# Who computes the low part of a weight tile in the SSD phase: VectorE alone, or VectorE and Pool in turn

## The chip, the cores and the metric

One Trainium2 chip, one core of it. The metric is the device time of one execution in microseconds, here the median of three runs. Engines are named as in the profile: PE (TensorE), PEld (its weight loads), ACT (ScalarE), DVE (VectorE), POOL (GpSimd), SP (SyncE, which issues the DMAs).

## What is computed

Two decoder layers on 512 prompt tokens and 8 samples of 4 tokens, in float32. Layer 0 is a dilated sliding-window attention, layer 1 a Mamba-2 SSD mixer. The change lies in the SSD mixer alone:

```
z, xbc, dt_raw = split_sizes(u @ w_in, SSD_SPLITS)
xbc, conv_new = causal_conv(xbc, conv0, conv_w, conv_b)
xbc = jax.nn.silu(xbc)
...
y, h_new = ssd_scan(xs, dt, a, bm, cm, h0g)
y = y + d_skip * xs
y = y * jax.nn.silu(z)
yg = yg * lax.rsqrt(jnp.mean(yg * yg, axis=-1, keepdims=True) + NORM_EPS)
return y @ w_out, h_new, conv_new
```

The scan runs over chunks of 128 tokens, for 4 head groups of 8 heads.

## The kernel before

The program has five parts in a row: a norm phase, the attention phase, a mix phase (output product, norm, residual), the SSD phase (`ssd_phase`) and a second mix phase. All use 544 token columns (512 prompt and 32 sample tokens).

**Weight tiles.** Every large product is made as three products of float32r halves: a weight tile `w` (128 x 1024) is split into a high part `whi`, a rounded copy by ACT (L2012), and a low part `wlo = w - whi`, a subtraction (L2259). The activations are split likewise into `uhi` and `ulo`. PE then makes 48 matmuls of 272 columns for one tile (L1860): `uhi,whi`, `ulo,whi`, `uhi,wlo` for 8 slices of the contraction and two halves of the columns. The three buffers `w`, `whi`, `wlo` are rings of two slots (`PAIR` = 2); tile i uses slot i % 2.

**Tiles of the SSD phase.** There are 48 (`SSD_TILES`): 24 of kind C (x, B and C columns, six for each head group), 16 of kind Z (the gate), and 8 of kind O (tiles 40 to 47, the first half of the output product). Tiles 0 and 1 are split before the phase. Behind product i follow: ACT copies the product out of PSUM, makes `whi` of tile i + 2, and VectorE its `wlo`. The `wlo` of tiles 2 to 48 are made in this phase, 47 in all.

**What sets the order.** `ssd_events` writes one list (`SSD_EVENTS`) of items with slot numbers by hand; four slots are one weight tile. All engines walk the same list in the same order, and each issues its own share of an item, so a wait in front of one item holds back everything behind it on that engine. The items that matter here (e is the head group, k the chunk, the number in brackets):

- `E` i: end of tile i. ACT copies it out; POOL copies `past` and `tails` for C tiles (L2450, L2461, L2462); SP waits for the low part of tile i + 2 and loads tile i + 4.
- `WL` i + 2: low part of tile i + 2, right behind `E` i.
- `TAP`: three convolution steps per C tile on DVE (L2269), both inputs in SBUF.
- `SOFT`: the softplus of dt, a chain of small DVE operations (L2233 to L2254), once.
- `SG` k: 8 DVE operations that set up the decay matrix of a chunk (L2336); ACT then takes exponentials. `WT` k: the decay matrix times C B (DVE, L2362).
- `XE` k: `x_end`, on POOL (L2488), read by the state product `ST` k on PE (L1977). `HS` k and `YA` k: scaling of the sample states and adding to y, on POOL (L2504, L2496).
- `OS`: a PE product (L1966) behind `OC`, an ACT copy (L2201) that stands behind the exponentials of `SG` 2 and `SG` 3.
- `ZA` e: three POOL additions (L2508, L2509, L2511) of the squares of gated y. `SUM` e: two PE products (L1991) that read the sum; DVE makes `var` of it (L2427, L2429).
- `YH` k: DVE makes the low part of slice k of y for the O tiles (L2292).

**What waits for the low part.** The semaphore `wlo_ready` counts finished low parts. PE waits for it ahead of a tile's first matmul, SP ahead of the load two tiles on. Here are the lines; the last two are VectorE's:

```
pe.wait_ge(wlo_ready, i + 1)
sp.wait_ge(wlo_ready, i + PAIR + 1)
dve.wait_ge(whi_ready, i + 1)
dve.tensor_tensor(wlo[:, r], w[:, r], whi[:, r].bitcast(F32), ALU.subtract).then_inc(wlo_ready, 1)
```

In the attention phase POOL makes all low parts (L1385); in the SSD and mix phases VectorE does.

Of the kernel before, what the change touches and what calls it, by code (L numbers as in the profile page):

```python
# [8 lines left out]
F32 = mybir.dt.float32  # L9
F32R = mybir.dt.float32r  # L10
ALU = mybir.AluOpType
# [17 lines left out]
PAIR = 2  # L29
# [1519 lines left out]
def ssd_phase(nc, uhi, ulo, ident, ring_w, held_sb, w_in_dram, w_out, tables, params, states, y_dram, p_out, s_out_dram, scratch):  # L1549

    w, whi, wlo = ring_w
# [7 lines left out]
    with ExitStack() as ctx:  # L1559
# [59 lines left out]
        s = m.sem  # L1619
        held_back = s("held_back")  # L1620
        wd_in, consts_in, w_in = s("wd_in"), s("consts_in"), [s(f"w_in{r}") for r in range(PAIR)]
        whi_ready, wlo_ready, proj_ready = s("whi_ready"), s("wlo_ready"), s("proj_ready")
        full = [s(f"full{b}") for b in range(BANKS)]
        setup, setup_act, setup_pe = s("setup"), s("setup_act"), s("setup_pe")
        dt_f_ready, nw_ready, acs_ready, acs_f_ready, shifted = \
# [43 lines left out]
        def conv_index(i):  # L1669

            return sum(1 for kind, _, _ in SSD_TILES[:i] if kind == "C")
# [41 lines left out]
        def _(sp):  # L1713
            def load_w(i):
                sp.dma_start(w[:, i % PAIR].rearrange("p (k n) -> p k n", k=KD), ssd_tile(w_in_dram, w_out, i)) \
                    .then_inc(w_in[i % PAIR], 16)
# [33 lines left out]
            for _, item, e in SSD_EVENTS:  # L1750
                what = item[0]
                if what == "E":
                    i = item[1]
                    if i + 2 * PAIR < NRING:
                        sp.wait_ge(wlo_ready, i + PAIR + 1)
                        load_w(i + 2 * PAIR)
                elif what == "PAR" and e + 1 < NG:
                    sp.wait_ge(par_ready, e + 1)
# [6 lines left out]
                elif what == "BN":  # L1765

                    g, k = e + 1, item[1]
# [76 lines left out]
        def _(pe):  # L1844
# [3 lines left out]
            def project(i, q):  # L1848

                r = i % PAIR  # L1850
                if q == 0:
                    pe.wait_ge(wlo_ready, i + 1)
                    if i >= PAIR:
                        pe.wait_ge(*slot_free(i - PAIR))
                for kk in range(KD // 4 * q, KD // 4 * (q + 1)):
                    if i == NIN:
                        pe.wait_ge(part_lo, kk + 1)
                    for a, b in ((whi, uhi), (whi, ulo), (wlo, uhi)):
                        for h in range(2):
                            last = pe.matmul(proj[:, r, h, 0:HALF], a[:, r, kk * P:(kk + 1) * P],  # L1860
                                             b[:, kk, h * HALF:(h + 1) * HALF],
                                             start=(kk == 0 and a is whi and b is uhi),
                                             stop=(kk == KD - 1 and a is wlo))
                    if kk < KD - 1 and i in (NIN - 1, NTILES - 1):
                        last.then_inc(used, 1)
                if q == 3:
                    last.then_inc(proj_ready, 1)
# [350 lines left out]
        def _(dve):  # L2218
# [37 lines left out]
            def w_low(i):  # L2256
                r = i % PAIR
                dve.wait_ge(whi_ready, i + 1)
                dve.tensor_tensor(wlo[:, r], w[:, r], whi[:, r].bitcast(F32), ALU.subtract).then_inc(wlo_ready, 1)  # L2259

            def tap(i, k):
                _, e, t = SSD_TILES[i]
# [7 lines left out]
                                         scalar=par[:, e % 2, t, NB * PRE + k:NB * PRE + k + 1],  # L2270
                                         in1=x, op0=ALU.mult, op1=ALU.add).then_inc(conv_ready, 1)

            dve.sem_inc(wlo_ready, PAIR)
            dve.memset(raw[:, :, :], 0.0).then_inc(zeroed, 1)
            dve.memset(decay[:, 0], 0.0).then_inc(zeroed, 1)
            then(dve.memset(c_own[:, :], 0.0))
# [4 lines left out]
            for _, item, e in SSD_EVENTS:  # L2281
                what = item[0]
                k = item[1] if len(item) > 1 else None
                if what == "WL":
                    w_low(k)
                elif what == "TAP":
                    tap(k, item[2])
                elif what == "SOFT":
# [31 lines left out]
                elif what == "SG":  # L2320
                    n, c = 5 * e + k, CHUNKS[k]
                    r = ROWS[c]
# [45 lines left out]
                elif what == "YD":  # L2368
                    n, c = 5 * e + k, CHUNKS[k]
                    r = ROWS[c]  # L2370
# [70 lines left out]
        def _(pool):  # L2441
# [11 lines left out]
            def keep_tail(i):  # L2453
                _, e, t = SSD_TILES[i]
                n = conv_index(i)
                if t == 0 and e >= 2:
# [5 lines left out]
                pool.tensor_copy(tails[:, e % 2, t, PRE:TAIL].rearrange("p (n k) -> p n k", n=NB), runs[:, :, NT:NT + PRE]) \  # L2462
                    .then_inc(tail_ready, 1)

            for _, item, e in SSD_EVENTS:
                what = item[0]
                k = item[1] if len(item) > 1 else None
                if what == "E":
                    if SSD_TILES[k][0] == "C":
                        past(k)  # L2470
                    if SSD_TILES[k][0] == "C":
# [1 line left out]
                elif what == "XE":  # L2473
                    n, r = 5 * e + k, ROWS[CHUNKS[k]]
# [154 lines left out]
```

## Time and profile before

| | |
|---|---|
| median of three runs | 1431.95 us (1427.76 to 1433.5) |
| the profiled execution, time | 1431.52 us |
| the profiled execution, span from first to last instruction | 1429.7 us |
| mean granted TensorE clock | 0.97 |
| PE busy over the span | 1336.1 us, 93% |
| DVE busy | 781.6 us, 55% |
| ACT busy | 641.8 us, 45% |
| POOL busy | 467.8 us, 33% |
| SSD phase, first to last product | 902.7 to 1361.0 us of the span |

The span is the profiled execution without what lies around it, 1.8 us. Busy shares are averages over the five parts. What counts in the SSD phase is in which places PE stands still, and which wait ended last there.

### The profile page before, as it was taken

What the parts mean: (1) busy time and instruction counts of PE and PEld (TensorE: products, weight loads), DVE (VectorE), ACT (ScalarE), POOL (GpSimd) and SP (SyncE); (2) the same over time, 40 slices, a digit from 0 to 9 for tenths busy, and PEclk for the clock granted to TensorE, in tenths of its full rate; (3) what the DMA queues carried; (4) which work ended last, traced back from release to release, by engine and by line L of the source; (5) the groups of instructions that cost most, each with busy time, mean ns of one, the idle gap of its engine ahead of it and who ended that gap; (6) DMA issues with size and microseconds to landing.
All of it is one profiled execution on the core that took longest, in us unless ns stands there. A gap on an engine that the chain in (4) does not pass through costs nothing. (4 is left out here: it accounts for less than half of the span.)

```text
span 1429.7 us, 29707 instructions
## 1 busy us (share of the span) xinstructions
PE 1336.1 (93%) x11026; PEld 1284.0 (90%) x11026; DVE 781.6 (55%) x1493; ACT 641.8 (45%) x1425; POOL 467.8 (33%) x399
## 2 busy tenths in 40 slices
PE   5999999999999999999999896899999988989996
PEld 5999999999899999999999895798888978878996
DVE  4454435454345444355453136577979678686444
ACT  4333433343334334343344334465676655654332
POOL 0555422454324543235522212003334144142011
PEclk9999999999999999999999998899999999999998
DMA  5574333743335633357422252534545626523251
GB/s 183 147 208 120 85 105 98 219 125 99 89 101 159 170 99 92 94 175 226 104 72 77 76 181 88 139 86 126 161 115 156 197 63 199 185 73 105 83 160 70
DMA packets 313415, 182.62 MB, mean 128 GB/s; under 512 B 75232, under 2 KB 302256, under 8 KB 312880
## 3 DMA queue, kind: packets, MB, share of 16 engines
q1 hardware_dynamic: 313264, 180.64, 44.4%
q8 instruction: 91, 1.49, 0.4%
q14 instruction: 60, 0.49, 0.1%
HBM read 155.01 MB, written 46.41 MB: 141 GB/s over the span
## 5 line engine op out<-in xcount | busy, mean ns | idle before, releaser
L1385 POOL TENSOR_TENSOR wlo<-w,whi 128x1024 fp32r<-128x1024 f32 x95 | 228.3, 2403 | 473.6 <-ACT whi L1043 473.6
L892 PE MATMUL at_proj<-uhi,whi 128*128 128x272 f32 x1536 | 334.8, 299 | 7.1 <-PEq L2527 2.5
L892 PE MATMUL at_proj<-uhi,wlo 128*128 128x272 f32 x1536 | 319.3, 289 | 0.0
L892 PE MATMUL at_proj<-ulo,whi 128*128 128x272 f32 x1536 | 318.7, 289 | 0.0
L1043 ACT ACTIVATE whi<-w 128x1024 fp32r<-128x1024 f32 x95 | 100.7, 1060 | 352.8 <-PE at_proj L892 325.5
L892 PEld LDWEIGHTS at_proj<-uhi,whi 128*128 128x128 f32 x1536 | 240.9, 190 | 9.8 <-issue 5.9
L892 PEld LDWEIGHTS at_proj<-ulo,whi 128*128 128x128 f32 x1536 | 243.2, 190 | 0.0
L892 PEld LDWEIGHTS at_proj<-uhi,wlo 128*128 128x128 f32 x1536 | 241.9, 190 | 0.0
L1860 PE MATMUL sd_proj<-uhi,whi 128*128 128x272 f32 x768 | 173.6, 308 | 7.9 <-DVE ulo L2292 3.3
L1860 PE MATMUL sd_proj<-uhi,wlo 128*128 128x272 f32 x768 | 163.6, 295 | 0.0
L1860 PE MATMUL sd_proj<-ulo,whi 128*128 128x272 f32 x768 | 163.4, 295 | 0.0
L1860 PEld LDWEIGHTS sd_proj<-uhi,whi 128*128 128x128 f32 x768 | 126.2, 196 | 18.4 <-issue 7.2
L1187 DVE TENSOR_TENSOR at_straight<-at_proj,at_cos 128x544 f32<-128x544 f32 x60 | 43.4, 724 | 165.9 <-PE at_proj L892 139.5
L1860 PEld LDWEIGHTS sd_proj<-ulo,whi 128*128 128x128 f32 x768 | 125.6, 196 | 0.0
L1860 PEld LDWEIGHTS sd_proj<-uhi,wlo 128*128 128x128 f32 x768 | 125.0, 196 | 0.0
L2259 DVE TENSOR_TENSOR wlo<-w,whi 128x1024 fp32r<-128x1024 f32 x47 | 60.3, 1284 | 50.5 <-ACT whi L2012 50.5
L1053 ACT ACTIVATE at_probs<-at_probs,at_neg_top 128x128 f32<-128x128 f32 (+1 forms) x192 | 79.5, 415 | 2.1 <-ACT yg L1085 0.8
L1060 ACT ACTIVATE at_probs_t<-at_small 128x512 f32<-128x512 f32 x64 | 36.5, 570 | 74.2 <-PE at_small L902 73.8
L1212 DVE TENSOR_TENSOR at_probs<-at_small,at_masks 128x512 f32<-128x512 f32 x32 | 22.1, 691 | 85.1 <-PE at_small L928 84.3
L2269 DVE SCALAR_TENSOR_TENSOR sd_conv<-raw,sd_par,sd_conv 128x568 f32<-128x568 f32 x72 | 64.0, 889 | 0.9
L1002 PE MATMUL at_out_t<-at_probs_t,at_v_rows 128*128 128x128 f32 x480 | 64.2, 277 | 0.0
L355 PE MATMUL m_acc<-uhi,whi 128*128 128x272 f32 x256 | 55.0, 296 | 9.3 <-PEq L2532 6.1
(301 smaller groups left out, 2275.7 us busy)
## 6 DMA issues: line engine op xcount, KB each, us to landing
w<-in_attn_w_in_dram SPq DMA_DIRECT2D x88, 512.0 KB, 4.4
w<-in_ssd_w_in_dram SPq DMA_DIRECT2D x40, 512.0 KB, 4.2
w<-in_attn_w_out_dram SPq DMA_DIRECT2D x16, 512.0 KB, 4.1
sd_h<-in_state_ssm_dram SPq DMA_DIRECT2D x16, 512.0 KB, 6.6
sd_bc<-acs_p SPq DMA_DIRECT2D x16, 512.0 KB, 5.4
out_s_ssm_dram<-sd_h SPq DMA_DIRECT2D x16, 512.0 KB, 3.1
w<-in_ssd_w_out_dram SPq DMA_DIRECT2D x16, 512.0 KB, 3.9
at_k_cache<-in_cache_kv_w_dram SPq DMA_DIRECT2D x384, 16.0 KB, 2.8
```

What stands on the lines that cost most here:

```text
L355: last = pe.matmul(acc[:, r, h, 0:HALF], a[:, r, k * P:(k + 1) * P], b[:, k, h * HALF:(h + 1) * HALF], start=(k == 0 and a is whi and b is ...
L892: last = pe.matmul(proj[:, r, h, 0:HALF], a[:, r, kk * P:(kk + 1) * P], b[:, kk, h * HALF:(h + 1) * HALF], start=(kk == 0 and a is whi and ...
L1002: last = pe.matmul(strided(out_t[h % 2][:, :], w_, qt), v_rows[:, w_, kt, :], square(probs_t[:, n % 2, j * P:(j + 1) * P], w_), start=(SLO ...
L1043: act.activation(whi[:, t % PAIR], w[:, t % PAIR], ACT.Copy).then_inc(whi_ready, 1)
L1053: last = act.activation(x, x, ACT.Exp, bias=neg_top[:, w_, qt, h:h + 1], scale=SCALE, accum_out=den[:, w_, qt, h:h + 1])
L1060: act.activation(dst, src, ACT.Copy).then_inc(signal, 1)
L1187: dve.tensor_tensor(two(straight[:, :]), halves(x), two(cos[:, :]), ALU.mult).then_inc(turned_ready, 1)
L1212: last = dve.tensor_tensor(blocks(dst, 4), blocks(b[:, :], 4), masks[:, w_, :].unsqueeze(1).broadcast_to([P, 4, P]), ALU.add)
L1385: pool.tensor_tensor(wlo[:, r], w[:, r], whi[:, r].bitcast(F32), ALU.subtract).then_inc(wlo_ready, 1)
L1860: last = pe.matmul(proj[:, r, h, 0:HALF], a[:, r, kk * P:(kk + 1) * P], b[:, kk, h * HALF:(h + 1) * HALF], start=(kk == 0 and a is whi and ...
L2259: dve.tensor_tensor(wlo[:, r], w[:, r], whi[:, r].bitcast(F32), ALU.subtract).then_inc(wlo_ready, 1)
L2269: dve.scalar_tensor_tensor(out=x, in0=raw[:, n % 2, k:k + COMP], scalar=par[:, e % 2, t, NB * PRE + k:NB * PRE + k + 1], in1=x, op0=ALU.mu ...
```

## The change

In the SSD phase the low parts of odd tiles (3, 5, ..., 47: 23 of the 47) are made by POOL, those of even tiles (2, 4, ..., 48: 24) by VectorE as before. POOL makes them at the place of `WL` in the same list, so ahead of what POOL does for later items. The one counter becomes two, one for each ring slot.

```
-        whi_ready, wlo_ready, proj_ready = s("whi_ready"), s("wlo_ready"), s("proj_ready")
+        whi_ready, wlo_ready, proj_ready = s("whi_ready"), [s(f"wlo_ready{r}") for r in range(PAIR)], s("proj_ready")
...
-                        sp.wait_ge(wlo_ready, i + PAIR + 1)
+                        sp.wait_ge(wlo_ready[i % PAIR], i // PAIR + 2)
...
-                    pe.wait_ge(wlo_ready, i + 1)
+                    pe.wait_ge(wlo_ready[r], i // PAIR + 1)
...
-            dve.sem_inc(wlo_ready, PAIR)
+            dve.sem_inc(wlo_ready[0], 1)
...
-                    w_low(k)
+                    if k % PAIR == 0:
+                        w_low(k)
...
+            def w_low(i):
+                r = i % PAIR
+                pool.wait_ge(whi_ready, i + 1)
+                pool.tensor_tensor(wlo[:, r], w[:, r], whi[:, r].bitcast(F32), ALU.subtract).then_inc(wlo_ready[r], 1)
+
+            pool.sem_inc(wlo_ready[1], 1)
             for _, item, e in SSD_EVENTS:
                 what = item[0]
                 k = item[1] if len(item) > 1 else None
-                if what == "E":
+                if what == "WL":
+                    if k % PAIR:
+                        w_low(k)
+                elif what == "E":
```

Line numbers of POOL's own operations rise by ten (L2508 is L2518 in the changed kernel), those of DVE's from L2298 on by one. PE's order is the same. Three places of POOL's order, with every instruction that it issues there:

The end of the SSD phase on POOL before (`XE`, `HS` and `YA` of the last head group, with the three `sd_z` additions of `ZA` 2 and `ZA` 3):

```order
L2496 TENSOR_TENSOR y<-y,sd_tmp 128x4x128
L2508 TENSOR_TENSOR sd_z<-sd_z 128x544
L2509 TENSOR_TENSOR sd_z<-sd_z 128x544
L2511 TENSOR_TENSOR sd_z<-sd_z 128x544
L2488 TENSOR_TENSOR sd_x_end<-sd_x_rows,sd_to_end 128x512
L2496 TENSOR_TENSOR y<-y,sd_tmp 128x4x128
L2504 TENSOR_TENSOR sd_h<-sd_h,sd_decay_rows 128x512 x3
L2488 TENSOR_TENSOR sd_x_end<-sd_x_rows,sd_to_end 128x512
L2496 TENSOR_TENSOR y<-y,sd_tmp 128x4x128
L2508 TENSOR_TENSOR sd_z<-sd_z 128x544
L2509 TENSOR_TENSOR sd_z<-sd_z 128x544
L2511 TENSOR_TENSOR sd_z<-sd_z 128x544
```

The same stretch in the changed kernel, its first part (`YA`, then `ZA` 2):

```order
L2506 TENSOR_TENSOR y<-y,sd_tmp 128x4x128
L2469 TENSOR_TENSOR wlo<-w,whi 128x1024
L2518 TENSOR_TENSOR sd_z<-sd_z 128x544
L2519 TENSOR_TENSOR sd_z<-sd_z 128x544
L2521 TENSOR_TENSOR sd_z<-sd_z 128x544
```

The low part of tile 37 now stands ahead of `ZA` 2. And its last part, from the last `XE` on:

```order
L2498 TENSOR_TENSOR sd_x_end<-sd_x_rows,sd_to_end 128x512
L2469 TENSOR_TENSOR wlo<-w,whi 128x1024
L2506 TENSOR_TENSOR y<-y,sd_tmp 128x4x128
L2469 TENSOR_TENSOR wlo<-w,whi 128x1024 x2
L2518 TENSOR_TENSOR sd_z<-sd_z 128x544
L2519 TENSOR_TENSOR sd_z<-sd_z 128x544
L2521 TENSOR_TENSOR sd_z<-sd_z 128x544
L2469 TENSOR_TENSOR wlo<-w,whi 128x1024 x2
```

The low part of tile 39 now stands behind that `XE`, those of tiles 41 and 43 ahead of `ZA` 3, those of 45 and 47 behind it.

The start of the scan of head group 0 on POOL in the changed kernel (before, the two `wlo` were not there and the two `sd_x_end`, `XE` 0 and `XE` 1, followed each other):

```order
L2469 TENSOR_TENSOR wlo<-w,whi 128x1024
L2498 TENSOR_TENSOR sd_x_end<-sd_x_rows,sd_to_end 32x512
L2469 TENSOR_TENSOR wlo<-w,whi 128x1024
L2498 TENSOR_TENSOR sd_x_end<-sd_x_rows,sd_to_end 128x512
L2514 TENSOR_TENSOR sd_h<-sd_h,sd_decay_rows 128x512 x3
```

The low part of tile 9 now stands between `XE` 0 and `XE` 1.

Late in the scan of head group 2 on POOL in the changed kernel (`past` and `tails` of tile 27, `HS` 6 and 7, then `XE` 4):

```order
L2451 COPY raw<-sd_par 128x8x3
L2462 COPY sd_tails<-raw 128x3
L2463 COPY sd_tails<-raw 128x24
L2514 TENSOR_TENSOR sd_h<-sd_h,sd_decay_rows 128x512 x2
L2469 TENSOR_TENSOR wlo<-w,whi 128x1024
L2498 TENSOR_TENSOR sd_x_end<-sd_x_rows,sd_to_end 128x512
```

The low part of tile 29 now stands ahead of `XE` 4.

## Rows read from the trace of the kernel before

**Rows 1.** The page, its first line.

```profile
span 1429.7 us, 29707 instructions
```

**Rows 2.** Stretches: busy time of each engine, PEclk, DMA share, GB/s (start:end length first).

```profile
902.70:1361.00 458.30, 428.00 (x3302) 393.75 (x3302) 342.75 (x673) 272.38 (x481) 126.05 (x152) 0.96 0.45 131
1084.90:1088.30 3.40, 3.40 (x17) 3.40 (x16) 3.40 (x5) 2.14 (x4) 0.00 (x0) 0.50 0.10 18
```

**Rows 3.** Waits of PE, 890 to 1365: us in total, times, longest.

```profile
PE sd_small L1966 <- ACT sd_state_rows L2201: 8.6, 3, 3.3
PE sd_small L1991 <- POOL sd_z L2511: 2.5, 2, 1.4
PE sd_small L1983 <- DVE sd_var L2427: 2.0, 2, 1.0
PE sd_small L1983 <- DVE sd_h L2416: 0.9, 3, 0.5
```

**Rows 4.** The page's groups (busy us, mean ns; idle before, what ended it).

```profile
L1385 POOL TENSOR_TENSOR wlo<-w,whi 128x1024 fp32r<-128x1024 f32 x95 | 228.3, 2403 | 473.6 <-ACT whi L1043 473.6
L2259 DVE TENSOR_TENSOR wlo<-w,whi 128x1024 fp32r<-128x1024 f32 x47 | 60.3, 1284 | 50.5 <-ACT whi L2012 50.5
```

**Rows 5.** An attention line, both inputs in SBUF: durations min/median/max in ns.

```profile
L1316 DVE TENSOR_TENSOR at_probs<-at_probs,at_factor x80: 277/684/2884, 186.8 to 779.8; 128x512 f32<-128x512 f32 x48, 128x256 f32<-128x256 f32 x16, 128x128 f32<-128x128 f32 x16
```

**Rows 6.** Timeline around tile 42 (start, length in us, engine, line): high part 43, `SUM` 3.

```profile
1323.53 1.05 ACT L2012 ACTIVATE whi<-w 128x1024 fp32r<-128x1024 f32 x1
...
1327.32 1.08 PE L1991 MATMUL sd_small<-sd_z,sd_ones 128*128 128x272 f32 x4
```

**Rows 7.** Timeline of POOL: first addition of `ZA` 3.

```profile
1316.47 1.36 POOL L2508 TENSOR_TENSOR sd_z<-sd_z 128x544 f32<-128x544 f32 x1 [15.31 <-ACT sd_z L2208]
```

**Rows 8.** Timeline, start of scan 0: high part 9 (ACT), `XE` 1, three `HS` (POOL), `SG` 2 and 3 (DVE).

```profile
975.80 1.05 ACT L2012 ACTIVATE whi<-w 128x1024 fp32r<-128x1024 f32 x1
...
973.66 1.05 POOL L2488 TENSOR_TENSOR sd_x_end<-sd_x_rows,sd_to_end 128x512 f32<-128x512 f32 x1 [0.91 <-ACT sd_x_rows L2189]
980.54 3.08 POOL L2504 TENSOR_TENSOR sd_h<-sd_h,sd_decay_rows 128x512 f32<-128x512 f32 x3 [5.83 <-ACT sd_h_t L2170]
...
979.36 4.34 DVE L2336 TENSOR_SCALAR sd_decay<-sd_bc,sd_acs,sd_dt_log 128x128 f32<-128x128 f32 x8
...
984.23 2.13 DVE L2336 TENSOR_SCALAR sd_decay<-sd_bc,sd_acs,sd_dt_log 128x128 f32<-128x128 f32 x8
```

**Rows 9.** Timeline, late in scan 2: `past` 27, `HS` 6 and 7, `XE` 4 (POOL), low part 29 (DVE), `ST` 4 (PE).

```profile
1189.67 4.59 POOL L2450 COPY raw<-sd_par 128x24 f32<-128x24 f32 x1 [3.73 <-ACT raw L2024]
...
1194.49 2.03 POOL L2504 TENSOR_TENSOR sd_h<-sd_h,sd_decay_rows 128x512 f32<-128x512 f32 x2
1196.48 1.55 POOL L2488 TENSOR_TENSOR sd_x_end<-sd_x_rows,sd_to_end 128x512 f32<-128x512 f32 x1
...
1192.98 1.21 DVE L2259 TENSOR_TENSOR wlo<-w,whi 128x1024 fp32r<-128x1024 f32 x1
...
1198.13 1.10 PE L1977 MATMUL sd_small<-sd_x_end,sd_b_rows 128*128 128x512 f32 x2 [2.27 <-issue]
```

**Rows 10.** Timeline: last `YA` ahead of `ZA` 2 (POOL), and `SUM` 2 (PE).

```profile
1265.70 1.64 POOL L2496 TENSOR_TENSOR y<-y,sd_tmp 128x512 f32<-128x512 f32 x1 [4.85 <-DVE y L2377]
...
1273.38 0.93 PE L1991 MATMUL sd_small<-sd_z,sd_ones 128*128 128x272 f32 x3 [1.45 <-POOL sd_z L2511]
```

**Rows 11.** Timeline, early (DVE): low part 3, two taps of tile 1, start of `SOFT`.

```profile
923.43 1.22 DVE L2259 TENSOR_TENSOR wlo<-w,whi 128x1024 fp32r<-128x1024 f32 x1 [2.97 <-ACT whi L2012]
924.57 1.65 DVE L2269 SCALAR_TENSOR_TENSOR sd_conv<-raw,sd_par,sd_conv 128x568 f32<-128x568 f32 x2
926.64 0.29 DVE L2233 TENSOR_TENSOR y<-sd_small,sd_rows 128x128 f32<-128x128 f32 x1 [0.42 <-PE sd_small L1846]
```

**Rows 12.** Timeline, tile 40: high part 41 (ACT), slice 5 of `YH` (DVE).

```profile
1308.32 1.05 ACT L2012 ACTIVATE whi<-w 128x1024 fp32r<-128x1024 f32 x1
...
1309.94 0.72 DVE L2292 TENSOR_TENSOR ulo<-xbc,uhi 128x544 fp32r<-128x544 f32 x1 [1.28 <-ACT uhi L2123]
```

More of the change, by code:

```diff
@@ L2258, in w_low @@
                 dve.wait_ge(whi_ready, i + 1)
-                dve.tensor_tensor(wlo[:, r], w[:, r], whi[:, r].bitcast(F32), ALU.subtract).then_inc(wlo_ready, 1)
+                dve.tensor_tensor(wlo[:, r], w[:, r], whi[:, r].bitcast(F32), ALU.subtract).then_inc(wlo_ready[r], 1)
             def tap(i, k):
```

## The prediction

> **What bounds the kernel now.** I read the page first for the span, 1429.7 us [rows 1]; the profiled execution took 1431.52 us, which is 0.4 us under the median of 1431.95 us, so what I add to the one I may add to the other. Then I cut out the SSD phase, the only one that changes: 458.3 us, of which PE is busy 428.0 and DVE 342.75 [rows 2]. The reader should see that PE bounds this phase and stands still for some 30 us of it; a shorter DVE list is worth only what it takes from those 30 us. So the third view is the list of PE's waits, and the question for each is which wait ended last. The longest sum there is `OS`, which waits for an ACT copy (8.6 us in 3 places); two waits are for POOL's `sd_z` (2.5 us), and those for DVE are small: `var` 2.0 us in 2, `sd_h` 0.9 us in 3 [rows 3]. Last I read DVE's low parts: 47 of 1284 ns, and 50.5 us of idle time in front of them because the high part was not there yet [rows 4]. DVE often has time to spare there.
>
> **What the change takes away.** 23 low parts leave DVE: 23 x 1.28 = 29.5 us of DVE time, and with them part of its 50.5 us of waiting. For this to show, an odd low part must lie in an unbroken run of DVE work that ends in one of PE's waits. Going along DVE's timeline from each PE wait backwards to the last place where DVE was idle, I find an odd low part in only one: the run of scan 0 with tile 11, which ends in the `sd_h` waits. I take 0.5 us for it; the bounds are 0 and the 0.9 us of the row [rows 3].
>
> **What it adds.** 23 low parts on POOL. The same instruction with the same shapes takes 2403 ns there in the attention phase [rows 4], so 23 x 2.40 = 55 us on an engine that is busy 126 of 458 us [rows 2]. None of PE's waits on `wlo` itself should grow: in the attention phase, where POOL makes every low part at the pace of the same products, it stands 473.6 us in front of the high parts [rows 4], so it keeps up with PE. SP's wait for odd tiles ends 1.2 us later, which costs nothing, as the load issued there is needed a tile later. Three things cost.
>
> First, **POOL's order**. POOL now stands in front of an odd low part until the high part is there, and what is behind it waits too.
>
> *Tile 43 and `ZA` 3.* The high part of 43 ends at 1323.53 + 1.05 = 1324.58 [rows 6]. `ZA` 3 ran at 1316.47 [rows 7], long before, and now stands behind: low part to 1324.6 + 2.4 = 1327.0, three additions of 1.36 us each, as the first now takes [rows 7], to 1331.1. PE reaches `SUM` 3 at 1327.32 [rows 6], in the middle of tile 42, and PE works in order: it stands 1331.2 - 1327.3 = 3.9 us. Nothing later gives this back, as tiles 42 to 47 run without a gap. Both ends hang on PE's tile 41, so shifts upstream do not change the difference. Bounds 3.5 and 4.3.
>
> *Tile 29 and `XE` 4 of scan 2.* PE waits 2.27 us here and goes on at 1198.13 [rows 9], 0.1 us after POOL's `XE` 4. POOL's chain is `past` 27 (4.59 us), two `HS`, `XE` 4. The copy ended when DVE's low part 29 ended (1192.98 + 1.21 = 1194.19) [rows 9]. With that gone it ends 1.2 us earlier, but 2.4 us of low part stand between `HS` and `XE`: +1.2, and +0.3 for taps that get in between. I take 1.5; bounds -2.0 (the copy gets in behind DVE's first instruction) and 2.4.
>
> Second, **the access to SBUF that DVE and POOL share**. An attention multiplication with both inputs in SBUF takes 684 ns in the median and 2884 at most [rows 5]: 2.2 us more, nearly one whole low part of POOL. `SG`, eight instructions, takes 4.34 us while POOL runs three `HS`, and 2.13 as `SG` 3 right behind, with POOL idle [rows 8]. So while POOL makes a low part, DVE's taps, `SG`, `WT` and `YH` stand still, and 1.22 us on DVE have become 2.40 us for both. Where DVE has such work ready and PE waits for its end, that costs about 2.40 - 1.22 = 1.2 us; where not, nothing.
>
> *Tile 3 and `SOFT`.* Low part 3 starts at 923.43 and will run to 925.8 instead of 924.65; the two taps behind it (1.65 us) then end at 927.4, and `SOFT`, which started at 926.64 [rows 11], starts 0.8 us later. It ends in PE's wait for tile 4. +0.8; bounds 0 and 2.4.
>
> *Tile 9 and scan 0.* Low part 9 runs from 976.85 to 979.3; `XE` 1, now at 973.66, follows to 980.3, and three `HS` from 980.54 on [rows 8]. `SG` 2, now from 979.36 to 983.70, gets one of its eight in per POOL instruction and ends near 984.7. ACT's exponentials and the copy ahead of `OS` follow it, so that PE wait grows by 1.0. Bounds 0 and 2.4.
>
> *Tile 37 and `ZA` 2.* Low part 37 starts when `YA` ends, 1265.70 + 1.64 = 1267.34 [rows 10], and pushes `ZA` 2 and `SUM` 2 (now 1273.38) back by 2.4. The two waits for `var` behind it (2.0 us for two places [rows 3]) hang on DVE, which is later by 1.2 only. They take up the rest: +1.2; bounds 0 and 2.4.
>
> *Tile 41 and `YH`.* The high part ends at 1309.37; POOL holds the access to 1311.8, and slice 5, now at 1309.94 [rows 12], waits 1.9. Two slices on, DVE has no low part 41 to make and regains 1.2: +0.7; bounds 0 and 1.9.
>
> Third, **the clock**. After waits of 2 to 3 us the granted clock often stood at 0.50, the lower of its two levels, for 3.4 us (1084.9 to 1088.3 [rows 2]), which costs 1.7 us of work. I count one more such stretch, for `SUM` 3: +1.7; bounds 0 and three of them, 5.1.
>
> **Sum.** -0.5 + 3.9 + 1.5 + 0.8 + 1.0 + 1.2 + 0.7 + 1.7 = 10.3 us. 1431.95 + 10.3 = 1442 us, slower by 0.7%. All low ends: -0.9 + 3.5 - 2.0 = +0.6, so 1432.6. All high ends: 0 + 4.3 + 2.4 + 2.4 + 2.4 + 2.4 + 1.9 + 5.1 = 20.9, so 1452.9.
>
> **Rivals.**
>
> *The engines share more kindly.* Each gets in between two instructions of the other, the port costs nothing, and only POOL's order is left: 3.9 - 0.5 + 1.7 = 5.1, and with tile 29 at -2.0 only 3.1. That is 1435 to 1437, no measurable change. For it: three `HS` kept their pace beside `SG`. Against: the 2884 ns of [rows 5]. The Trainium skill (SBUF — State Buffer, section Who interferes with whom) has it in between: the pair of ports is an exclusive lock, held for one instruction, and the second to issue waits until the first finishes. By that rule `past` 27 would have waited for one DVE instruction. The trace disagrees, as the copy took 4.59 us [rows 9], more than any one DVE instruction around it; by the rule alone tile 29 would turn from +1.5 into about -2.0 and the sum would be 6.8, an estimate from that page. Chance of this rival 0.27.
>
> *Nothing reaches PE.* The low parts are on time and PE comes to `SUM` 3 later than I think, so that the 3.9 us are covered: 1432. It needs PE at `SUM` 3 by 1331 instead of 1327.3; nothing in tile 42 suggests that. Chance 0.07.
>
> *Faster: DVE's waiting was the cost.* DVE no longer stands in front of 23 high parts, and taps, `SG` and `WT` behind them go up to 5 us earlier. If half of PE's DVE waits went, some 6 us, with four half-clock stretches of 1.7 us, that is -12.8; with `SUM` 3 still +3.9 about -9, so 1423. It decides if runs that end in PE's waits begin in front of odd low parts. Against it: I found one such run. Chance 0.07.
>
> *The port costs everywhere.* All 23 places cost 1.2 us on PE, not a few: 27.6 + 3.9 = 31.5, so 1463. It needs DVE busy without a break behind every odd low part, up to a wait of PE. For it: behind each C tile the taps come right after the high part and so meet POOL's low part. Against: DVE's idle time [rows 4] lies behind most of them. Chance 0.09.
>
> **How the numbers follow.** A measurement of this kernel can tell about 0.5%, 7 us. The forecast has 0.50, all of it called slower, with its own range 1438 to 1448. Slower: 0.50 + 0.09 = 0.59. Same: 0.27 + 0.07 = 0.34. Faster: 0.07. The range leaves out the faster case and the case in which the port costs everywhere, and takes in the bounds: 1432 to 1452.
>
> **What would show it.** POOL's row for `wlo` in the SSD phase: 23 of about 2.4 us, DVE's 24. `SUM` 3 in tile 42 should show PE idle near 4 us, released by POOL's `sd_z`, so PE's sum for that wait goes from 2.5 to about 8 us in 3 places. `OS` in scan 0 and `ST` 4 in scan 2 should wait 1 to 1.5 us longer. Taps and `ulo` should show maxima above 2 us. DVE's busy time over the phase should fall by less than 29.5 us. I am wrong if `SUM` 3 does not wait, or if PE's waits for DVE shrink by more than a few us.

## The result, and the profile after

The changed kernel takes 1446.51 us (median of 4 runs, 1444.99 to 1448.80), the kernel before 1432.72 us in the runs beside it (4 runs, 1427.76 to 1437.26). The ratio is 1.0102, 95% interval 1.0083 to 1.0121: slower by 1.0%. The forecast was 1442 us, its range 1432 to 1452.

The profiled execution of after took 1445.15 us, with a span of 1443.0 us. To compare the phase in all kernels, I cut it from its first projection matmul to the first matmul of the second mix phase; both cuts hold the same 3302 matmuls. Stretches (start:end, length; busy time of PE, PEld, DVE, ACT, POOL; PEclk, DMA share, GB/s), of before:

```profile
903.29:1363.13 459.84, 428.00 (x3302) 393.75 (x3303) 343.66 (x674) 272.62 (x481) 126.05 (x152) 0.96 0.45 131
```

and of after:

```profile
903.54:1374.92 471.38, 427.95 (x3302) 391.14 (x3302) 342.01 (x651) 272.94 (x481) 176.15 (x175) 0.97 0.44 128
```

Length less PE's busy time is PE's idle time: 31.84 us before, 43.43 after. The phase is 11.5 us longer, and in these two profiles all of it is waiting; the busy time of PE stayed. DVE lost 23 low parts, 29.5 us by the prediction's working, and yet is busy for only 1.65 us less. Two questions follow: who waits, and where did DVE's relief go?

PE's waits of after, 890 to 1380 (us in total, times, longest):

```profile
PE sd_small L1966 <- ACT sd_state_rows L2201: 8.2, 3, 3.3
PE sd_small L1991 <- POOL sd_z L2521: 7.6, 3, 3.7
...
PE sd_proj L1860 <- DVE ulo L2293: 5.0, 3, 2.7
...
PE sd_small L1983 <- DVE sd_h L2417: 2.8, 4, 1.3
...
PE sd_small L1983 <- DVE sd_var L2428: 2.0, 2, 1.0
```

Against [rows 3], `SUM`'s wait for POOL went from 2.5 us in 2 places to 7.6 in 3; the waits of L1983 for `sd_h` from 0.9 to 2.8; `OS` (8.6 to 8.2) and `var` did not grow. POOL's row on the page of after:

```profile
L2469 POOL TENSOR_TENSOR wlo<-w,whi 128x1024 fp32r<-128x1024 f32 x23 | 55.5, 2412 | 84.9 <-ACT whi L2012 84.9
```

The length is the 2403 ns of the attention phase [rows 4]; 84.9 us is how long POOL stands in front of high parts. DVE's groups, 880 to 1385, of before. They are the taps, `SG`, and `FN`, the last step of the norm, which scales y:

```profile
L2269 DVE SCALAR_TENSOR_TENSOR sd_conv<-raw,sd_par,sd_conv 128x568 f32<-128x568 f32 x72 | 64.0, 889 | 0.9
L2336 DVE TENSOR_SCALAR sd_decay<-sd_bc,sd_acs,sd_dt_log 128x128 f32<-128x128 f32 (+1 forms) x160 | 56.5, 423 | 0.0
L2435 DVE SCALAR_TENSOR_TENSOR y<-y,sd_nw_col,sd_var 128x272 f32<-128x272 f32 x32 | 16.3, 574 | 0.0
```

and of after, with the 24 low parts that DVE keeps:

```profile
L2269 DVE SCALAR_TENSOR_TENSOR sd_conv<-raw,sd_par,sd_conv 128x568 f32<-128x568 f32 x72 | 77.0, 1070 | 11.1 <-ACT sd_conv L2032 10.2
L2337 DVE TENSOR_SCALAR sd_decay<-sd_bc,sd_acs,sd_dt_log 128x128 f32<-128x128 f32 (+1 forms) x160 | 61.7, 455 | 0.0
L2259 DVE TENSOR_TENSOR wlo<-w,whi 128x1024 fp32r<-128x1024 f32 x24 | 31.0, 1293 | 28.4 <-ACT whi L2012 28.3
L2436 DVE SCALAR_TENSOR_TENSOR y<-y,sd_nw_col,sd_var 128x272 f32<-128x272 f32 x32 | 22.2, 758 | 0.5 <-ACT sd_var L2212 0.5
```

The same instructions take longer: taps +13.0 us, `FN` +5.9, `SG` +5.2. That alone is 24 of the 29.5 us that were freed.

The place that carried the prediction, `SUM` 3. POOL's timeline (start, length, idle before):

```profile
1330.96 2.38 POOL L2469 TENSOR_TENSOR wlo<-w,whi 128x1024 fp32r<-128x1024 f32 x1 [14.62 <-ACT whi L2012]
1333.30 1.34 POOL L2518 TENSOR_TENSOR sd_z<-sd_z 128x544 f32<-128x544 f32 x1
1334.59 1.33 POOL L2519 TENSOR_TENSOR sd_z<-sd_z 128x544 f32<-128x544 f32 x1
1336.00 1.33 POOL L2521 TENSOR_TENSOR sd_z<-sd_z 128x544 f32<-128x544 f32 x1
...
1337.47 0.79 PE L1991 MATMUL sd_small<-sd_z,sd_ones 128*128 128x272 f32 x1 [3.69 <-POOL sd_z L2521]
```

POOL had stood for 14.62 us in front of high part 43. The last input of `ZA` 3, behind it in POOL's list, was ready at 1321.5, over 9 us before POOL went on; PE then stood for 3.69 us.

### The profile page after: what moved, and what is told of

It is laid out like the page before. It is cut to its first block and busy times, and to the rows that moved or that the text cites. A ratio compares the mean times of both kernels' runs of the same rounds, so it can differ in the third digit from the quotient of the medians.

```text
span 1443.0 us, 29708 instructions
## 1 busy us (share of the span) xinstructions
PE 1340.2 (93%) x11026; PEld 1285.3 (89%) x11026; DVE 776.8 (54%) x1470; ACT 641.9 (44%) x1425; POOL 518.1 (36%) x422
## 5 line engine op out<-in xcount | busy, mean ns | idle before, releaser
L1385 POOL TENSOR_TENSOR wlo<-w,whi 128x1024 fp32r<-128x1024 f32 x95 | 228.4, 2404 | 474.1 <-ACT whi L1043 474.1
L1187 DVE TENSOR_TENSOR at_straight<-at_proj,at_cos 128x544 f32<-128x544 f32 x60 | 43.4, 724 | 167.4 <-PE at_proj L892 140.4
L2469 POOL TENSOR_TENSOR wlo<-w,whi 128x1024 fp32r<-128x1024 f32 x23 | 55.5, 2412 | 84.9 <-ACT whi L2012 84.9
L2269 DVE SCALAR_TENSOR_TENSOR sd_conv<-raw,sd_par,sd_conv 128x568 f32<-128x568 f32 x72 | 77.0, 1070 | 11.1 <-ACT sd_conv L2032 10.2
L1060 ACT ACTIVATE at_probs_t<-at_small 128x512 f32<-128x512 f32 x64 | 36.4, 569 | 74.2 <-PE at_small L902 73.9
```

The lines of the kernel that those rows point to most:

```text
L1060: act.activation(dst, src, ACT.Copy).then_inc(signal, 1)
L1187: dve.tensor_tensor(two(straight[:, :]), halves(x), two(cos[:, :]), ALU.mult).then_inc(turned_ready, 1)
L1385: pool.tensor_tensor(wlo[:, r], w[:, r], whi[:, r].bitcast(F32), ALU.subtract).then_inc(wlo_ready, 1)
L2269: dve.scalar_tensor_tensor(out=x, in0=raw[:, n % 2, k:k + COMP], scalar=par[:, e % 2, t, NB * PRE + k:NB * PRE + k + 1], in1=x, op0=ALU.mu ...
L2469: pool.tensor_tensor(wlo[:, r], w[:, r], whi[:, r].bitcast(F32), ALU.subtract).then_inc(wlo_ready[r], 1)
```

## The experiments

**Two theories.** *Order*: on POOL a low part stands in front of steps that PE waits for (`ZA` 2 and 3, `XE`). *Access*: while POOL makes a low part, DVE's instructions that need the same SBUF access stand still, and PE waits for DVE. The table has every run; idle is stretch less PE busy, as above.

| run | ratio to before, 95% | stretch | PE busy | PE idle |
|---|---|---|---|---|
| before | 1 | 459.84 | 428.00 | 31.8 |
| own slots, all on DVE | 0.9995 (0.9983 to 1.0006) | 457.05 | 422.23 | 34.8 |
| **the change** | 1.0102 (1.0083 to 1.0121) | 471.38 | 427.95 | 43.4 |
| 43 on DVE | 1.0076 (1.0049 to 1.0103) | 468.74 | 430.60 | 38.1 |
| four behind | 1.0057 (1.0044 to 1.0070) | 464.13 | 426.46 | 37.7 |
| the same again | 1.0036 (1.0023 to 1.0050) | 466.27 | 429.86 | 36.4 |
| 8 columns | 0.9970 (0.9951 to 0.9989) | 454.47 | 423.11 | 31.4 |
| even tiles | 1.0053 (1.0031 to 1.0076) | 470.52 | 431.98 | 38.5 |
| halves | 1.0124 (1.0091 to 1.0156) | 471.28 | 430.18 | 41.1 |
| quiet eight | 0.9984 (0.9961 to 1.0007) | 459.69 | 425.93 | 33.8 |
| all on POOL | 1.0172 (1.0128 to 1.0217) | 482.59 | 430.97 | 51.6 |
| behind the taps | 1.0365 (1.0332 to 1.0398) | 514.02 | 440.42 | 73.6 |
| 16 tap places | 1.0005 (0.9986 to 1.0024) | 463.08 | 427.51 | 35.6 |
| 7 scan places | 1.0011 (0.9986 to 1.0036) | 462.81 | 427.78 | 35.0 |

Before and own slots do the same work at the same places, so their mean, 33.3 us, is the level for idle, and their difference of 3 us shows how far single profiles can differ; a smaller difference in the last column means little by itself. PE's busy time for the same matmuls goes from 422 to 432 us outside the run behind the taps.

**Own slots.** All low parts on DVE; the semaphores stay split.

```diff
-                    if k % PAIR == 0:
+                    if not (False):
                         w_low(k)
...
-                    if k % PAIR:
+                    if False:
                         w_low(k)
```

> One semaphore for each slot, all 47 low parts on VectorE as before. Both theories (POOL's order; the SBUF access that POOL and VectorE share) expect the time of before, 1432.7 us within 3 us: the waits compare the same events, only on two semaphores. A third theory, that the split semaphore itself delays PE or SP (46 more first waits of its own kind), would show as 1436 us or more with POOL's 23 low parts not there.

1432.97 us, beside 1433.00 of before. The split semaphore costs nothing that can be measured (0.1% at most), so what follows comes of moving work to POOL.

**43 on DVE.** DVE first, then POOL:

```diff
-                    if k % PAIR == 0:
+                    if not (k % PAIR and k != 43):
...
-                    if k % PAIR:
+                    if k % PAIR and k != 43:
```

> As the change, but the low part of tile 43 stays on VectorE: POOL reaches the three additions of scan 3 at once. Order theory: PE's idle 3.66 us ahead of SUM 3 goes to 0, and with it perhaps the half-clock stretch behind it (1.7 us), so 1446.5 - 3.7 = 1442.8 to 1441.1 us, and everything before tile 42 stays as it is. Access theory: 22 of 23 places are left, 1443 us too. If SUM 3's wait is not the order's doing, the time stays at 1446.5.

1444.56 us, ratio 1.0076. The waits of PE, 890 to 1380:

```profile
PE sd_small L1991 <- POOL sd_z L2521: 3.9, 2, 2.9
```

Three waits have become two, 7.6 us has become 3.9: `SUM` 3's wait is gone, so low part 43 on POOL made it. (That its place in the list did, and not the work, is shown by the next run, in which POOL makes 43 behind `ZA` 3 and the wait is gone too.) The intervals of 1.0076 and 1.0102 overlap, so the time alone does not show it: idle fell by 5.3 us, but PE was busy for 2.7 us longer.

**Four behind.** POOL keeps all 23, but takes four of them up later:

```diff
-                    if k % PAIR:
+                    if k % PAIR and k not in (9, 29, 37, 43):
                         w_low(k)
...
+                after = {("XE", 1, 0): 9, ("XE", 4, 2): 29, ("ZA", None, 2): 37, ("ZA", None, 3): 43}.get((what, k, e))
+                if after:
+                    w_low(after)
```

> As the change, 23 low parts on POOL, but four of them stand behind the step that they stood in front of: 9 behind XE 1 of scan 0, 29 behind XE 4 of scan 2, 37 behind ZA 2, 43 behind ZA 3. The amount of POOL work is the same, only its order is that of before where the prediction priced it. Order theory: the waits for SUM 2 (2.84 us, before 1.42) and SUM 3 (3.66 us, before 0) and the clock go back, and most of the 13.8 us with them: 1434 to 1437 us. Access theory: SUM 3 and SUM 2 give 3.7 + 1.4 us and 1.7 us of clock, the rest stays, as VectorE's taps, SG, WT, FN and ulo are still stretched: 1439 to 1442 us, with taps' maximum still above 2.5 us.

1441.54 us, ratio 1.0057; on a later occasion (last run) 1.0036. The stretches of the two:

```profile
906.58:1370.71 464.13, 426.46 (x3302) 391.11 (x3302) 343.02 (x651) 272.97 (x481) 176.18 (x175) 0.96 0.44 130
```

```profile
904.29:1370.56 466.27, 429.86 (x3302) 393.99 (x3303) 340.80 (x651) 273.15 (x481) 177.63 (x175) 0.96 0.44 129
```

Idle is 37.7 and 36.4 us, mean 37.0: the order of four low parts is worth about 43.4 - 37.0 = 6.4 us, and 37.0 - 33.3 = 3.7 us stay. DVE's busy time is about that of the change (343.0 and 340.8 us against 342.0), so its instructions are stretched as before. Of the 6.4 us, 3.7 are `SUM` 3's and 0.7 are a wait at `ST` 1 in scan 0 that goes with low part 9. Moving 29 gained nothing that shows: the waits around `ST` 4 sum to 2.8 us with the change, 3.0 and 2.6 here. At `ZA` 2 the order gave back 2.3 us (`SUM` 2 waits 0.6 us, 2.9 with the change), and all of it was taken again, as DVE's timeline of the second occasion shows, with POOL's below it:

```profile
1273.65 6.55 DVE L2337 TENSOR_SCALAR sd_decay<-sd_bc,sd_acs,sd_dt_log 128x128 f32<-128x128 f32 x8
1280.12 0.68 DVE L2395 TENSOR_TENSOR sd_tmp<-sd_small,sd_grown 128x512 f32<-128x512 f32 x1
...
1274.42 1.33 POOL L2521 TENSOR_TENSOR sd_z<-sd_z 128x544 f32<-128x544 f32 x1
1275.72 2.37 POOL L2469 TENSOR_TENSOR wlo<-w,whi 128x1024 fp32r<-128x1024 f32 x1
1278.05 1.04 POOL L2498 TENSOR_TENSOR sd_x_end<-sd_x_rows,sd_to_end 128x512 f32<-128x512 f32 x1
```

Eight `SG` take 6.55 us here and 5.48 with the change; with POOL idle they take 2.13 [rows 8]. PE then waits 2.3 us for the `sd_tmp` behind them, where with the change it did not wait.

**8 columns.**

```diff
-                pool.tensor_tensor(wlo[:, r], w[:, r], whi[:, r].bitcast(F32), ALU.subtract).then_inc(wlo_ready[r], 1)
+                pool.tensor_tensor(wlo[:, r, 0:8], w[:, r, 0:8], whi[:, r, 0:8].bitcast(F32), ALU.subtract).then_inc(wlo_ready[r], 1)
```

> As the change, but POOL makes only 8 of the 1024 columns of each odd low part; the other 1016 columns are left out. POOL still stands in front of every high part, but keeps SBUF for some 0.1 us and not for 2.4 us, and VectorE is rid of 29.5 us. Access theory: taps' mean back at 0.89 us, VectorE's busy time over the phase falls from 342.6 us to about 316 us, SUM 3 waits 1.4 us, all other growth goes: 1429 to 1434 us. Order theory (standing in front of the high part is what costs): SUM 3 1.4 us, the other places as in the change: 1441 to 1444 us.

1428.58 us, just under what access expected, and at the other end from order's 1441. Its stretch, and its taps in the groups:

```profile
904.26:1358.73 454.47, 423.11 (x3302) 387.96 (x3302) 316.40 (x651) 272.48 (x481) 125.82 (x175) 0.97 0.45 132
```

```profile
L2269 DVE SCALAR_TENSOR_TENSOR sd_conv<-raw,sd_par,sd_conv 128x568 f32<-128x568 f32 x72 | 64.2, 892 | 12.0 <-ACT sd_conv L2032 11.1
```

DVE is busy for 27 us less and the taps are as before. POOL's instruction takes 0.20 us, and `SUM` 3 still waits 1.5 us. So standing in front of high parts costs PE little by itself; the 2.4 us behind that stand cost. Those 2.4 us belong to both theories, since the run shortens what stands in POOL's queue as well as what holds the access. The run is also a bound: freeing DVE of half its low parts, at the price of that 1.5 us, is worth 0.3% (0.1 to 0.5%).

**Even tiles.** DVE first, then POOL:

```diff
-                    if k % PAIR == 0:
+                    if not (k % PAIR == 0):
...
-                    if k % PAIR:
+                    if k % PAIR == 0:
```

> As the change, but POOL makes the low parts of the even tiles (24) and VectorE those of the odd ones. On POOL none of them then stands right in front of ZA 0 to 3, or of XE 4 of scan 2. Access theory: as with the four odd ones moved behind (1441.5 us), since 24 low parts of 2.4 us meet the same taps, SG, WT and FN: 1438 to 1444 us, taps' mean near 1.07 us. Order theory: 1433 to 1437 us, as the steps that PE waits for on POOL are free.

1443.66 us beside 1436.41 (ratio 1.0053), inside access's range. No even low part stands right in front of `ZA` 0 to 2 or of `XE` 4 in scan 2. Against what was expected, low part 42 does stand in front of `ZA` 3, but it costs nothing: the additions end at 1335.5, and PE comes to `SUM` 3 at 1338.1. Idle is still 5.2 us over the level, though taps were stretched less than expected (mean 962 ns). PE waits longer at `OS` in scan 3 (4.2 us, before 3.3) and `ST` 4 in scan 2 (3.2 us, before 2.3), and anew for a late `ST` in scan 0 (1.2 us): 24 other low parts find other things to stand in the way of. Another 1.2 us are neither order nor access: in front of the first matmul behind the phase PE waits 4.4 us, and 3.2 in every run in which DVE makes low part 48, the last, which takes 1.2 us longer on POOL.

**Halves.** Each low part on POOL in two:

```diff
+                h = KD * P // 2
+                pool.tensor_tensor(wlo[:, r, 0:h], w[:, r, 0:h], whi[:, r, 0:h].bitcast(F32), ALU.subtract)
+                pool.tensor_tensor(wlo[:, r, h:], w[:, r, h:], whi[:, r, h:].bitcast(F32), ALU.subtract).then_inc(wlo_ready[r], 1)
```

> As the change, but POOL makes each odd low part in two instructions of 512 columns, 1.2 us each. If the access is held for one instruction, a VectorE instruction gets in between: the maximum of the taps goes from 2.96 us to about 1.8 us, the excess of the blocked instructions from about 23 us to about 12, the low part on POOL takes longer than 2.4 us where VectorE has work; PE's waits for ulo and HN fall by about half: 1440 to 1443 us. If POOL keeps the access between two instructions that follow each other: maxima and time as in the change, 1446 us.

1453.75 us beside 1436.41; its interval, 1.0091 to 1.0156, contains the change's 1.0102. By line, duration min/median/max in ns, taps of the change, then of this run:

```profile
L2269 DVE SCALAR_TENSOR_TENSOR sd_conv<-raw,sd_par,sd_conv x72: 787/810/2959, 918.4 to 1227.1; 128x568 f32<-128x568 f32 x72
```

```profile
L2269 DVE SCALAR_TENSOR_TENSOR sd_conv<-raw,sd_par,sd_conv x72: 787/810/1884, 919.2 to 1228.1; 128x568 f32<-128x568 f32 x72
...
L2471 POOL TENSOR_TENSOR wlo<-w,whi x23: 1262/1296/2298, 925.9 to 1363.5; 128x512 fp32r<-128x512 f32 x23
```

The worst tap fell by 1075 ns, nearly one half's length, to about the 1827 ns of before, and now POOL's second half is held itself, by up to 1.0 us beside `WT` and 0.5 beside a tap: the access does change hands between two instructions. Idle fell by 2.3 us only, less than single profiles differ by. Two things in the trace work against the gain: two halves take 1.3 us each, together 0.2 more than one whole (`SUM` 3 waits 3.8 us), and a low part that alternates with DVE ends later for what is queued on POOL (the second half of 37 is the one of 2298 ns, and `SUM` 2 waits 3.0 us). The expected gain in time was not there.

**Quiet eight.** The last two lines stand behind `ZA`.

```diff
+            QUIET = (7, 17, 25, 27, 35, 43, 45, 47)
...
-                    if k % PAIR:
+                    if k in QUIET and k != 43:
...
+                    if e == 3:
+                        w_low(43)
```

> POOL makes only the eight low parts during which, in the trace with four of them moved, no VectorE instruction was stretched (7, 17, 25, 27, 35, 43 behind ZA 3, 45, 47); VectorE makes the other 39. Access theory: no cost, 1432.7 us within 3 us, taps' mean at 0.89 us and maximum 1.83 us as before. Rival (each low part on POOL costs alike, by its 2.4 us instead of 1.28 or by the waits for two engines): 8/23 of the 8.8 us that are left with four moved, so 1435.8 us, or of all 13.8 us, so 1437.5 us.

1434.99 us beside 1436.41, ratio 0.9984 (0.9961 to 1.0007): the rivals' 1.0022 and 1.0034 are outside. A low part on POOL that stretches no DVE instruction costs nothing that can be measured, nor does it gain anything.

**All on POOL.** POOL's condition becomes `if True:`, DVE's `if not (True):`.

> All 47 low parts of the phase on POOL, none on VectorE. Access theory: the excess on VectorE's instructions doubles from about 23 us to 45 to 50 us, the part of the cost that is not order (8.8 us) with it, and the order costs stay or grow (5 to 8 us): 1455 to 1462 us. Rival (VectorE's relief pays: the 8-column run got 4.4 us for 23 low parts): another 4 us back, 1442 to 1448 us.

1457.69 us (4 runs) beside 1436.41, ratio 1.0172; on the 1432.7 us that the expectation started from that is 1457.3 us, as access says. Its stretch:

```profile
900.03:1382.62 482.59, 430.97 (x3302) 393.26 (x3302) 344.65 (x627) 272.34 (x481) 234.31 (x199) 0.96 0.43 125
```

DVE, with no low part left to make, is busy for as long as before the change (344.65 against 343.66): some 60 us of work were taken from it, and about as much standing was put in their place.

**Behind the taps.** As four behind, but where tile k - 2 is a C tile, POOL waits for its third tap.

```diff
...
+                elif what == "TAP":
+                    if k % PAIR and item[2] == TAPS - 1:
+                        pool.wait_ge(conv_ready, 3 * conv_index(k) + 3)
+                        w_low(k + PAIR)
```

> As the run with four low parts moved (1.0057 of before), and where tile k - 2 is a convolution tile POOL starts the low part of k only behind that tile's third tap, so no tap meets it. If the stretched taps (10 of them, some 1.5 us each, 15 of the 23 us of excess) are what reaches PE: 1434 to 1437 us, taps' mean 0.89 us. If they are hidden, and SG, WT, FN and ulo carry the cost: 1440 to 1442 us, or more where PE now waits for a low part that comes too late (it has some 1.5 us to spare there).

1486.21 us: a miss for both. Waits of PE:

```profile
PE sd_proj L1860 <- POOL wlo L2469: 37.8, 11, 10.8
```

The first of them, tile 3, on POOL:

```profile
939.42 3.25 POOL L2469 TENSOR_TENSOR wlo<-w,whi 128x1024 fp32r<-128x1024 f32 x1 [15.80 <-DVE sd_conv L2269]
```

The 1.5 us to spare that the expectation names were counted in the list's slots, not in time. The third tap comes late wherever DVE has a long run in front of it, `SOFT` for one, and PE waited up to 10.8 us. It tells nothing on the taps, only that a low part must not hang on DVE's queue.

**Tap places, scan places, and both.** `OWN` is the set that POOL makes; here the first. The second is (9, 11, 19, 29, 37, 39, 41), with 9, 29 and 37 moved as in four behind.

```diff
+            OWN = (3, 5, 7, 13, 15, 17, 21, 23, 25, 27, 31, 33, 35, 43, 45, 47)
...
-                    if k % PAIR == 0:
+                    if not (k in OWN):
...
+                after = {("ZA", None, 3): 43}.get((what, k, e))
```

> POOL makes 16 odd low parts: the eight quiet ones (43 behind ZA 3) and the eight that stretched taps alone (3, 5, 13, 15, 21, 23, 31, 33); VectorE makes the other 31, among them the seven that stretched SG, WT, FN or ulo. If the taps' stretch is hidden: the time of before within 3 us, 1433 to 1436 us. If it is what costs: 1439 to 1441 us.

> The counterpart: POOL makes only the seven low parts that stretched SG, WT, FN or ulo (9 behind XE 1, 11, 19, 29 behind XE 4, 37 behind ZA 2, 39, 41); VectorE makes the other 40, and the taps are free. If these seven carry the cost of access: 1440 to 1442 us, with longer PE waits for sd_h, sd_tmp and ulo. If the taps carry it: 1433 to 1436 us.

> The 16 low parts of the tap run and the seven of the scan run together, which is the kernel with four low parts moved once more, on another occasion. If the costs of the two halves add up (1.2 and 0.8 us over before): 1434 to 1437 us, mean granted clock as before, near 0.970, and the 1441.5 us of the first time were chance. If they do not add up: 1440 to 1443 us again, with PE's idle time near that of before and the mean granted clock at 0.966 as in the first five runs, so that what the two halves make together is time at the lower clock and not waiting.

1434.51, 1434.12 and 1440.60 us, beside 1433.31 for the first two and 1434.31 for the third. The stretches of the first and the second:

```profile
902.37:1365.45 463.08, 427.51 (x3302) 391.37 (x3303) 339.05 (x658) 272.69 (x481) 160.81 (x168) 0.96 0.44 130
```

```profile
902.56:1365.37 462.81, 427.78 (x3302) 391.98 (x3303) 348.27 (x667) 272.81 (x481) 138.59 (x159) 0.96 0.44 130
```

In idle time nothing speaks against adding the two up: 35.6 - 33.3 = 2.3 and 35.0 - 33.3 = 1.7, together 4.0, and both at once have 36.4 - 33.3 = 3.1 and 37.7 - 33.3 = 4.4, though none of these is far from the 3 us by which profiles differ. Neither part alone can be told from no change in its time: in the first the worst tap takes 2977 ns, and that reaches PE by no amount that can be measured. In time the sum is 2.0 us with bounds of several us, and both at once took 6.3 us in the last run, 8.5 in the earlier. Its mean granted clock was 0.968 in the last 12 runs and 0.966 in the earlier 5 (before: 0.969 and 0.970). Whether that is the rest, or the small intervals of the parts missed some, stays open: no run holds the clock fixed.

**Two places, over all 14 traces.** PE runs the same matmuls in the same order in all of them, so one wait can be followed from run to run. That is surer than the sums. The wait for slice 5 of `YH` is 2.7 us in the seven runs in which POOL makes low part 41 whole, 1.6 with halves, and 1.0 in the six in which POOL leaves 41 to DVE or makes 8 columns of it. With 8 columns:

```profile
1306.38 0.52 PE L1860 MATMUL sd_proj<-uhi,whi 128*128 128x272 f32 x2 [0.98 <-DVE ulo L2293]
```

With 8 columns POOL stands at the same place of its list, and DVE's slice waits for the same copy of ACT in front; only its own length differs, 0.72 us against 2.42. This 1.7 us is access alone. The wait at `SUM` 3 is 3.7 to 3.8 us in the three runs in which POOL makes all of 43 ahead of `ZA` 3, 1.5 with 8 columns, and 0 in the other ten. The additions of `ZA` 3 keep their length with the change (1.33 us), so this is order alone.

## Why the prediction was right, point by point

Slower, by somewhat more than forecast: 1442 us against 1446.5. The two mechanisms are the ones named, and the largest term was right in place and size. That the sum came near is in part luck: without the clock the terms add up to 8.6 us of waiting, their places gave 6.6, and places that had no term gave the other 5 of the 11.6 us. Of the signs that the prediction asked for, the longer waits at `OS` in scan 0 and `ST` 4 in scan 2 did not come; both became shorter. Where a wait or a length has no row here, it is read from the same two traces.

- **Tile 43 and `ZA` 3**, forecast +3.9: 3.7 us, by the chain that was worked out. Confirmed by 43 on DVE.
- **Tile 37 and `ZA` 2**, forecast +1.2: `SUM` 2 waits 2.9 us instead of 1.45 [rows 10], +1.4, and a wait of 0.5 for `sd_tmp` behind it is gone, so +0.9. The step by which the two waits for `var` "take up the rest" failed: they stay at 1.0 us each, and one of them stands behind `SUM` 1 and not here. The push was smaller than 2.4 us from the start. In before, two of the three additions of `ZA` 2 took 2.35 and 2.19 us beside DVE's low part 37 and `WT`; with low part 37 gone from DVE one took 2.32 and two took 1.33, so POOL's own additions regained 1.0.
- **Tile 29 and `XE` 4**, forecast +1.5: about +0.5. PE's timeline of after, and DVE's:

```profile
1196.92 1.10 PE L1977 MATMUL sd_small<-sd_x_end,sd_b_rows 128*128 128x512 f32 x2 [1.48 <-issue]
1199.32 0.51 PE L1983 MATMUL sd_small<-sd_b_parts,sd_x_parts 96*128 96x512 f32 x1 [1.30 <-DVE sd_h L2417]
...
1189.25 0.25 POOL L2451 COPY raw<-sd_par 128x24 f32<-128x24 f32 x1 [2.19 <-ACT raw L2024]
...
1192.09 5.43 DVE L2436 SCALAR_TENSOR_TENSOR y<-y,sd_nw_col,sd_var 128x272 f32<-128x272 f32 x4
```

  The copy took 0.25 us, not 4.59 [rows 9], so `XE` 4 was ready sooner and `ST` 4 waits 0.8 us less, on the side of the bound of -2.0. By the rule in the Trainium skill (SBUF — State Buffer, section Who interferes with whom) the second engine waits for one instruction of the first; the 0.25 us agree with it, the 4.59 us of before do not. But low part 29 then stood in `FN`'s way, 5.43 us for four, and PE took 1.30 us back in its wait at `HN`, a product for the sample states whose sum DVE adds behind `FN`.
- **Tile 41 and `YH`**, forecast +0.7: +1.7 (`ulo`'s waits 5.0 us, before 3.3). Slice 5, on DVE, and the low part, on POOL:

```profile
1314.49 2.42 DVE L2293 TENSOR_TENSOR ulo<-xbc,uhi 128x544 fp32r<-128x544 f32 x1 [1.28 <-ACT uhi L2123]
...
1313.99 2.34 POOL L2469 TENSOR_TENSOR wlo<-w,whi 128x1024 fp32r<-128x1024 f32 x1 [8.29 <-ACT whi L2012]
```

  The stretch of 1.7 us was forecast as 1.9; the step by which DVE "regains 1.2" two slices on was wrong, because the slices go by ACT's copies (1.28 us of idle time in front).
- **Tile 3 and `SOFT`**, forecast +0.8: nothing. `SOFT` did start 0.8 us later against the start of the phase, but it holds a wait for ACT, which I had not looked at. Of before, then of after:

```profile
928.88 0.25 DVE L2240 TENSOR_SCALAR y<-y 128x160 f32<-128x160 f32 x1 [0.94 <-ACT y L2136]
```

```profile
929.27 0.25 DVE L2240 TENSOR_SCALAR y<-y 128x160 f32<-128x160 f32 x1 [0.34 <-ACT y L2136]
```

  0.6 us of the 0.8 went into it, and PE's wait for tile 4 stays at 2.42 us.
- **Tile 9 and scan 0**, forecast +1.0: about +0.3. `OS` waits 0.4 us less, and `ST` 1 has a new wait of 0.7.
- **DVE's relief**, forecast -0.5: the `sd_h` wait in scan 0 (0.5 us) is gone. The 8 columns suggest that all of the relief would have been worth more, some 3.4 us of idle time (33.3 - 31.4, and the 1.5 us that it pays at `SUM` 3), about as much as profiles differ by; standing for POOL's low parts took DVE's time instead.
- **The clock**, forecast +1.7: the stretch came, but not the sum. Right behind `SUM` 3's wait of 3.69 us the granted clock stood at 0.50, its lower level, for 3.4 us:

```profile
1337.50:1340.90 3.40, 3.40 (x11) 2.92 (x12) 2.11 (x2) 0.00 (x0) 0.00 (x0) 0.50 0.00 0
```

  In before it was 1.00 at this place. Yet over the phase its mean was 0.97 against 0.96 of before, and PE's busy time is the same in both profiles: other such stretches are gone. That time varies by up to 10 us between runs, far more than this term.
- **Not forecast**: `HN` in scan 3 behind `FN` and low part 39, 1.1 us; an `sd_h` wait in scan 1, 0.7; the low part of 31 itself, 0.5; a transposition of `sd_state`, 0.4; the rest is smaller. The largest of them has the pattern of tile 41: DVE work with little slack, just behind a high part. I had gone through the low parts that already stood in a run before PE's waits, and not through all 23 times 2.4 us on POOL. In scan 1 a wait for `sd_state` also grew by 0.9, but it does so with own slots too, where POOL makes none.

**The rivals.** *More kindly* fell: single taps and `FN` stretch by up to 2.1 us, nearly a whole low part, and `ulo` by 1.7. *Nothing reaches PE* fell at `SUM` 3. *DVE's waiting was the cost* is bounded by the 8 columns at 0.3%. *The port costs everywhere* fell with the quiet eight: the low part costs where DVE has work of the blocked kind and PE waits for its end. Of the change's 10 us of idle time over the level, about 6.4 went when four low parts were moved. Most of the 3.7 that are left lie at two waits behind stretched DVE work, slice 5 of `YH` (1.7 us) and the `sd_tmp` behind `SG` (1.8 us over before); the split between the theories is no finer than the 3 us by which profiles differ.

No version here beats the kernel before: the one that is faster leaves work out, and of those that do all of it the quiet eight, the tap places and the scan places cannot be told from it.

## What to carry to other kernels

Moving work from one engine to another that shares its SBUF access can give back less than it seems: here 29.5 us of work left DVE and its busy time fell by 1.65. Count the moved instruction's whole length as a stop for the other engine wherever that one has work of the blocked kind, and only the other places as free. Then walk the new engine's queue and ask, for each moved instruction that waits for an input, what ready work stands behind it; here one such place was 3.7 of 10 us, and four together 6.4. Before summing, look for a wait inside the run that was pushed, since it takes the push up.

## What the runs showed of the hardware

From POOL to DVE the access goes over after each instruction in these traces: cutting POOL's low part in two brought the worst tap from 2959 to 1884 ns. What stands still is not only instructions with two large inputs in SBUF: one of `SG`, a tensor_scalar of 335 ns in the median, took 1491 beside an addition of `ZA` (of after, by line; before had 1489 at the same place). DVE's update of the scan's state, `sd_state`, whose third input is in PSUM, is not touched at all, though 68 of its 96 instructions overlapped POOL's work:

```profile
L2337 DVE TENSOR_SCALAR sd_decay<-sd_bc,sd_acs,sd_dt_log x160: 282/335/1491, 954.2 to 1279.0; 128x128 f32<-128x128 f32 x128, 32x32 f32<-32x32 f32 x32
...
L2408 DVE SCALAR_TENSOR_TENSOR sd_state<-sd_state,sd_chunk_decay,sd_small x96: 266/269/280, 999.1 to 1301.0; 128x64 f32<-128x64 f32 x96
```

The Trainium skill (SBUF — State Buffer, section Who interferes with whom) says that a tensor_scalar can enter a mode that uses both ports and can then contend. By the same section of the Trainium skill an instruction with at most one SBUF input, outside such modes, does not contend. The rows agree with both, though none tells the mode.

From DVE to POOL it does not always go over. In before, the small copy of [rows 9] was held for 4.59 us through seven DVE instructions that followed each other (a tap, four `FN`, `WT`, low part 29), and ended 0.07 us after the last; in after it took 0.25 us at the same place, with DVE at work too. What decides this was not found.
